# Expert stage: first products with a 512-column operand, gate factors from short operations

## What was changed

From tile 48 on, the two products that use the hi weights are one matmul with hi and lo activations side by side (512 columns, two halves of a bank); the product with the lo weights is added to the first half. ScalarE copies the second half to SBUF, VectorE adds the two halves, and ScalarE takes gelu of the sum in SBUF. The gate one-hots come from 16 operations on 128 elements a group, each with a bf16 source and one or two float32 columns as operands, where there were two wide operations with two tensor sources. Index and gate columns are now float32; some buffers move.

```diff
+WIDE_FROM = 48
...
+                    if i >= WIDE_FROM:
+                        for k in range(KD):
+                            pe.matmul(ps(bank, 1).rearrange("p (q t) -> p q t", q=2), u[0][:, k * P:(k + 1) * P], hT[:, :, k, :],
+                                      start=(k == 0), stop=False, skip_group_check=True)
+                            mm = pe.matmul(ps(bank, 1)[:, 0:T], u[1][:, k * P:(k + 1) * P], hT[:, 0, k, :], start=False,
+                                           stop=(k == KD - 1), skip_group_check=True)
+                        mm.then_inc(chunks_done, 1)
+                        return
...
                 def onehots(g):
-                    buf, t = g % 2, slice(4 * g, 4 * g + 4)
+                    buf = g % 2
                     if g >= 2:
                         vec.wait_ge(onehots_used, base + g - 1)
-                    vec.tensor_tensor(ij_onehot[:, buf], bcast(bcast(iota_half, 1, 4), 1, 2), bcast(routes[:, 0:2, t], 3, P),
-                                      ALU.is_equal).then_inc(*own.next())
-                    done()
-                    vec.tensor_tensor(gate_onehot[:, buf], bcast(ij_onehot[:, buf, 0], 1, 3), bcast(routes[:, 2:5, t], 3, P),
-                                      ALU.mult).then_inc(*own.mark(onehots_made))
+                    for q in range(4):
+                        t = 4 * g + q
+                        vec.tensor_scalar(j_onehot[:, buf, q, :], iota_half, routes[:, 1, t:t + 1], None, ALU.is_equal).then_inc(
+                            *own.next())
+                        for p in range(3):
+                            vec.tensor_scalar(gate_onehot[:, buf, p, q, :], iota_half, routes[:, 0, t:t + 1],
+                                              gate_parts[:, p, t:t + 1], ALU.is_equal, ALU.mult).then_inc(
+                                *(own.mark(onehots_made) if q == 3 and p == 2 else own.next()))
+
+                def add_halves(i):
+                    vec.wait_ge(small_out, wide_before + i - WIDE_FROM + 1)
+                    vec.tensor_tensor(hid[:, i % 3, :], small_sum, ps(HIDDEN_BANKS[i % 4], 1)[:, 0:T], ALU.add).then_inc(*own.mark(summed))
...
                     if i + 3 < 2 * NK:
                         lower_tile(first_u + i + 3)
+                    if WIDE_FROM <= i < NK:
+                        add_halves(i)
...
+                def small_half(i):
+                    if wide_before + i > WIDE_FROM:
+                        act.wait_ge(summed, wide_before + i - WIDE_FROM)
+                    if i >= 3:
+                        act.wait_ge(hid_stored[i % 3], stored_by(d0, i - 3))
+                    act.wait_ge(chunks_done, first_u + i + 1)
+                    act.activation(small_sum, ps(HIDDEN_BANKS[i % 4], 1)[:, T:2 * T], ACT.Copy).then_inc(small_out, 1)
+
+                def wide_hidden(i):
+                    act.wait_ge(summed, wide_before + i - WIDE_FROM + 1)
+                    act.activation(hid[:, i % 3, :], hid[:, i % 3, :], ACT.Gelu).then_inc(gelu_done, 1)
...
-                    if i < NK:
+                    if i < WIDE_FROM:
                         hidden(i)
+                    elif i < NK:
+                        small_half(i)
+                        if i > WIDE_FROM:
+                            wide_hidden(i - 1)
+                        if i == NK - 1:
+                            wide_hidden(i)
```

More of the change, by code:

```diff
@@ L335, in build @@
         rstd = lasting.take(16)
+        misc_at = lasting.at
         misc = lasting.take(512)
         norm_cols = misc[:, 128:128 + KD * (2 * 4 + 4)]
+        small_sum = misc[:, 228:228 + T]
         rounded = nc.alloc_sbuf_tensor_at("rounded", [P, 2 * KD * T + 2 * SPLIT * SLOT], F32R,
@@ L346, in build @@
         ring_lo = split_parts.take(SPLIT, SLOT)
-        halves = nc.alloc_sbuf_tensor_at("halves", [P, 5120], BF16, offset=SB_AT + 4 * pair_at)
-        half_parts = Memory(halves, 0, 5120)
-        ij_onehot = half_parts.take(2, 2, 4, P)
+        halves = nc.alloc_sbuf_tensor_at("halves", [P, 4096], BF16, offset=SB_AT + 4 * pair_at)
+        half_parts = Memory(halves, 0, 4096)
+        j_onehot = half_parts.take(2, 4, P)
         gate_onehot = half_parts.take(2, 3, 4, P)
@@ L354, in build @@
         full = Memory(sb, pair_at + 2560, 512).take(2, T)
[L355 to L358, removed]
+        routes = Memory(sb, pair_at + 2048, 512).take(2, T)
+        gate_parts = Memory(sb, pair_at + 3328, 768).take(3, T)
+        small = nc.alloc_sbuf_tensor_at("small", [P, P], BF16, offset=SB_AT + 4 * (misc_at + 4))
+        iota_half = Memory(small, 0, P).take(P)
         hid_back = Memory(sb, pair_at, 1024).take(4, T)
@@ L389, in build @@
         gates_placed = sem("gates_placed")
+        summed, small_out = sem("summed"), sem("small_out")
         gelu_done, multiplied = sem("gelu_done"), sem("multiplied")
@@ L1004, in gates @@
                         for p in range(3):
-                            mm = pe.matmul(ps(4 + buf, 1)[:, q * P:(q + 1) * P], ij_onehot[:, buf, 1, q, :],
+                            mm = pe.matmul(ps(4 + buf, 1)[:, q * P:(q + 1) * P], j_onehot[:, buf, q, :],
                                            gate_onehot[:, buf, p, q, :], start=(q == 0 and p == 0), stop=(p == 2),
@@ L1829, in rooted @@
                 done()
-            top8, sum8 = misc[:, 256:264], misc[:, 264:272]
+            top8, sum8 = misc[:, 100:108], misc[:, 108:116]
             def vec_mla(a, phase):
@@ L2386, in take_routes @@
                 def take_routes():
-                    rest = a["rest"]
+                    rest, parts_ = a["rest"], gate_parts
+                    half = gate_onehot[:, 1, 0].rearrange("p a b -> p (a b)")[:, 0:T]
                     vec.wait_ge(psum_for_vec, psum_v.up())
@@ L2391, in take_routes @@
                     g = ps(1, 1)[:, 0:T]
-                    vec.tensor_copy(routes[:, 2, :], g).then_inc(*own.next())
+                    vec.tensor_copy(half, g).then_inc(*own.next())
                     done()
-                    vec.tensor_tensor(rest[:, 0, :], g, routes[:, 2, :], ALU.subtract).then_inc(*own.mark(vec_served))
+                    vec.tensor_copy(parts_[:, 0, :], half).then_inc(*own.next())
                     done()
-                    vec.tensor_copy(routes[:, 3, :], rest[:, 0, :]).then_inc(*own.next())
+                    vec.tensor_tensor(rest[:, 0, :], g, parts_[:, 0, :], ALU.subtract).then_inc(*own.mark(vec_served))
@@ L2397, in take_routes @@
                     done()
-                    vec.tensor_tensor(rest[:, 1, :], rest[:, 0, :], routes[:, 3, :], ALU.subtract).then_inc(*own.next())
+                    vec.tensor_copy(half, rest[:, 0, :]).then_inc(*own.next())
                     done()
-                    vec.tensor_copy(routes[:, 4, :], rest[:, 1, :]).then_inc(*own.next())
+                    vec.tensor_copy(parts_[:, 1, :], half).then_inc(*own.next())
+                    done()
+                    vec.tensor_tensor(parts_[:, 2, :], rest[:, 0, :], parts_[:, 1, :], ALU.subtract).then_inc(*own.next())
@@ L2413, in apply_gates @@
+                def add_halves(i):
+                    vec.wait_ge(small_out, wide_before + i - WIDE_FROM + 1)
+                    vec.tensor_tensor(hid[:, i % 3, :], small_sum, ps(HIDDEN_BANKS[i % 4], 1)[:, 0:T], ALU.add).then_inc(*own.mark(summed))
+                wide_before = (NK - WIDE_FROM) * peers_before[phase]
                 def apply_gates(i):
@@ L2749, in act_mixers @@
                 hi_to(end["mix_out"] + 2)
-            sum8_ = misc[:, 264:272]
+            sum8_ = misc[:, 108:116]
             def act_cross(a):
```

## The program it belongs to

```python
def peer_ffn(x, w_q, sub_keys, u, v):
    q = (xb @ w_q).reshape(PEER_TOKEN_BLOCK, PEER_HEADS, 2, PEER_HALF)
    s = jnp.einsum('thcd,hckd->thck', q, sub_keys).astype(jnp.float32)
    ...
    top_s, pos = lax.top_k(cand_s, PEER_TOPK)
    eidx = jnp.take_along_axis(cand_i, pos, axis=-1)
    gate = jax.nn.softmax(top_s, axis=-1).astype(xb.dtype)
    h = jax.nn.gelu(jnp.einsum('thkd,td->thk', u[eidx], xb), approximate=False)
    return jnp.einsum('thk,thkd->td', gate * h, v[eidx])
```

## Baseline

| | before |
|---|---|
| median of three runs (range) | 2674.02 us (2672.93 to 2675.98) |
| profiled execution: own time, span | 2675.73 us, 2673.8 us |
| busy: TensorE, VectorE, ScalarE, GpSimd | 2502.3, 2002.8, 1107.6, 295.2 us |
| chain that ended last: TensorE, VectorE | 56%, 30% |
| of the chain: equality L2407, multiplication L2410 | 5%, 8% |
| first products L982, 256 columns, x6144 | 775.2 us busy, 0.126 us each |
| second products L1029, 512 columns, x3072 | 697.5 us busy, 0.227 us each |
| VectorE on two 128x256 f32 tiles (L2415) | 417 ns |

### Its profile

One profiled execution on the slowest core, in us unless ns is written; L12 is line 12 of the kernel. 1 busy time (PEld: TensorE's weight loads), 2 busy tenths in 40 slices (PEclk: granted clock), 3 DMA queues, 4 the chain that ended last, 5 costly groups with the idle time before them and its releaser, 6 DMA issues.

```text
span 2673.8 us, 41581 instructions
## 1 busy us (share of the span) xinstructions
PE 2502.3 (94%) x16494; PEld 2249.2 (84%) x16494; DVE 2002.8 (75%) x3049; ACT 1107.6 (41%) x1660; POOL 295.2 (11%) x122
## 2 busy tenths in 40 slices
PE   7998999999999999698999999999999698898999
PEld 7877998999988888567998999988888587787987
DVE  6568797999867766748797999866766766555675
ACT  3341344444454554120344444445455253334333
POOL 0000595000000000000495000000000102000000
PEclk9998999999999999779999999999999899898999
DMA  6544676666677777322676666677777441144545
GB/s 219 172 134 139 195 212 192 185 189 185 201 242 260 236 241 242 117 79 95 195 212 196 180 187 187 199 247 255 243 241 242 120 140 49 63 127 125 168 149 173
DMA packets 201425, 483.65 MB, mean 181 GB/s; under 512 B 24080, under 2 KB 93712, under 8 KB 200720
## 3 DMA queue, kind: packets, MB, share of 16 engines
q1 hardware_dynamic: 197632, 472.42, 57.2%
q10 hardware_dynamic: 3600, 8.57, 0.9%
HBM read 446.30 MB, written 34.60 MB: 180 GB/s over the span
## 4 chain that ended last, share of the span: by engine, by line
PE 56%; DVE 30%; POOL 5%; DMA 4%; ACT 3%; issue 2%; ACTq 0%; DVEq 0%; SPq 0%
PE psum L1029 26%; PE psum L805 19%; DVE rounded L1475 9%; DVE halves L2410 8%; DVE halves L2407 5%; POOL rounded L778 5%; PE psum L982 4%; DMA sb<-in_u_turned 3%; PE psum L1139 1%; DVE rounded L1471 1%; ACT rounded L2828 1%; ACT rounded L2492 1%; DVE sb L1510 1%; PE psum L1107 1%; PE psum L1105 1%
## 5 line engine op out<-in xcount | busy, mean ns | idle before, releaser
L1475 DVE TENSOR_TENSOR rounded<-sb,rounded 128x1024 fp32r<-128x1024 f32 (+3 forms) x696 | 813.0, 1174 | 409.6 <-ACT rounded L2828 231.4
L2828 ACT ACTIVATE rounded<-sb 128x1024 fp32r<-128x1024 f32 x512 | 542.7, 1060 | 788.6 <-PE psum L1029 333.2
L982 PE MATMUL psum<-rounded 128*128 128x256 f32 x6144 | 775.2, 285 | 14.4 <-POOL rounded L778 14.2
L982 PEld LDWEIGHTS psum<-rounded 128*128 128x128 f32 x6144 | 748.1, 192 | 18.0 <-POOL rounded L778 18.0
L1029 PE MATMUL psum<-rounded,weights 128*128 128x512 f32 x3072 | 697.5, 389 | 1.7 <-DVE weights L2419 1.3
L1029 PEld LDWEIGHTS psum<-rounded,weights 128*128 128x128 f32 x3072 | 576.4, 188 | 122.2 <-issue 2.9
L805 PE MATMUL psum<-rounded 128*128 128x256 f32 (+1 forms) x3924 | 599.5, 315 | 43.0 <-DVE rounded L1475 34.5
L805 PEld LDWEIGHTS psum<-rounded 128*128 128x128 f32 x3924 | 548.9, 197 | 90.8 <-DVE rounded L1475 28.3
L778 POOL TENSOR_TENSOR rounded<-sb,rounded 128x1024 fp32r<-128x1024 f32 x96 | 268.8, 2815 | 1178.0 <-ACT rounded L2828 1177.5
L2492 ACT ACTIVATE rounded<-sb 128x1024 fp32r<-128x1024 f32 (+2 forms) x222 | 206.8, 943 | 326.4 <-PE psum L805 206.5
L2410 DVE TENSOR_TENSOR halves<-halves,small 128x1536 bf16<-128x1536 bf16 x128 | 225.0, 1758 | 4.4
(11 more groups left out here) (366 smaller groups left out, 1521.4 us busy)
## 6 DMA issues: line engine op xcount, KB each, us to landing
sb<-in_u_turned SPq DMA_DIRECT2D x256, 512.0 KB, 4.0
sb<-in_peer_v SPq DMA_DIRECT2D x256, 512.0 KB, 3.5
hidden<-sb SPq DMA_DIRECT2D x256, 128.0 KB, 4.0
sb<-hidden SPq DMA_DIRECT2D x256, 128.0 KB, 3.4
sb<-in_ret_w_in SPq DMA_DIRECT2D x48, 512.0 KB, 3.9
sb<-in_ffn_w_up SPq DMA_DIRECT2D x40, 512.0 KB, 4.0
sb<-in_peer_w_q SPq DMA_DIRECT2D x32, 512.0 KB, 3.9
sb<-in_ffn_w_down SPq DMA_DIRECT2D x22, 512.0 KB, 4.2
```

The source lines that it names most:

```text
L982: mm = pe.matmul(ps(bank, 1)[:, 0:T], u[p][:, k * P:(k + 1) * P], hT[:, q, k, :], start=(k == 0 and w == 0), stop=(k == KD - 1 and w == 2))
L1475: vec.tensor_tensor(ring_lo[0:k, part, 0:wide], ring[0:k, slot, 0:wide], ring_hi[0:k, part, 0:wide].bitcast(F32), ALU.subtract).then_inc(c ...
L2828: act.activation(ring_hi[:, n % SPLIT, :], ring[:, n % RING, :], ACT.Copy).then_inc(tile_hi, 1)
```

## A guess before measuring

VectorE, busy 119.04 of 120 us, was taken to lead: +0.77 us a group, 49 us over 64 groups, plus 4 us for 12 tiles; twice, +106 us, less TensorE's 2 us, about 2778 us, range 2712 to 2850.

## Measured

Change in run time: +4.1%.

The kernel with the change takes 2784.65 us (2781.72 to 2790.54, 4 runs) against 2673.47 us of the kernel before in the same comparison: a ratio of 1.0414, 95% interval 1.0393 to 1.0434, slower by 111 us. (One correction to the description above: three tiles of parts are kept, not four.)

A forecast was written before the change was run, and what follows sets the result against it.

The forecast's parts named there:

- The direction and the mechanism: Gate-group tiles: VectorE leads and its round grows by 0.77 us a group; slower, chance 0.85.
- The price of the short operations: Sixteen gate operations on VectorE: 2.8 to 3.9 us a group, middle 3.35 taken, replacing wide operations at 2.92.
- The strongest rival: VectorE's run of sixteen hides fixed parts, about 0.1 us each; TensorE sets the pace, about 2630 us; faster, chance 0.12.
- TensorE's saving: First-product tiles: about 0.2 us saved a tile, but TensorE waits for VectorE, so only each phase's last five gain.
- the five tiles behind the last group: Last five first-product tiles of each phase: TensorE's saving shows only there, 2 us together.

## Afterwards

### Why the prediction was right, and where it was off

**The direction and the mechanism were right.** Slower was forecast, 2778 us within 2712 to 2850; 2784.65 us came out. The main cause is VectorE's own time in the stretch where the gate groups are built: its round grew from 4.06 to 4.80 us a group, with no idle time in it. That is +0.74 us against a forecast of +0.77, and the first products grew by 49.4 and 49.5 us in the two expert phases, 98.9 us of the 111. TensorE waited 113.3 us for the gate operations, where it had waited 11.6. Both parts of the change cause it: with the short operations alone the kernel took 2727.23 us (+54), with the wide products and additions alone 2735.69 us (+62).

**The price of the short operations was right, in part by luck.** It was put together from other stages: a fixed part of about 134 ns start to start with one column operand, 58 ns more for a second, and for 128 bf16 elements between nothing and the 68 ns that float32 elements cost. The middle of these bounds is 168 and 226 ns; measured are 163 and 223. The sixteen take 3.34 us a group against a forecast of 3.35, where the two wide operations that they replace took 2.92. That streaming in bf16 lies in the middle was shown by no row of the kernel before; it was taken without a reason, and that it fits, at about 30 of the 163 ns, is luck. The direction did not hang on it: at the lower bound, 2.8 us, a group with its addition still came out 0.2 us longer. The Trainium skill, "VectorE: DVE Perf Modes", The perf-mode tier table, states that such an operation on bf16 in SBUF runs at twice its float32 rate; the measured pace agrees, with about 0.23 ns an element against 0.53, an estimate that takes the fixed part from the float32 rows. The same page of the Trainium skill, in the section on the TRN2 errata, states that a fixed latency is paid between instructions, so that many small tiles pay it each time; here 4 x 0.134 + 12 x 0.192 = 2.8 us of the 3.34 us are fixed parts, the second operand's 58 ns among them, an estimate from the float32 rows.

**The strongest rival did not occur.** It had the fixed part of short operations hidden in a run of sixteen, at 0.1 us each, a price that no row gave, and the kernel at 2630 us. Within a run of sixteen the four operations of a token take 0.83 us start to start, 0.21 us each: no more is hidden than the 80 ns by which neighbours in a run of four overlapped elsewhere before.

**TensorE's saving was rightly put off the path, but mis-sized.** In a tile, eight pairs of 256-column matmuls, 0.126 us each, become eight 512-column ones of 0.227 us, which was to give 0.2 us. The 0.126 us is busy time over count of all tiles, and the 512- and 256-column matmuls, which now alternate, were given the paces of each alone. With VectorE relieved of half the short operations, a wide tile took 2.87 us (2.82 by those paces) and a narrow one 2.96 (3.02 by those paces): the gain is 0.09 us. So even with VectorE out of the way the wide products brought little: 2652.49 us, against 2659.03 with three 256-column matmuls, with intervals that overlap. The forecast for the faster side was too hopeful by that.

**What the prediction left out is the end of the first products.** It took the five tiles behind the last group as a gain of 2 us. Instead the second products, which nobody touched, took 354.5 and 354.0 us instead of 350.0 and 348.4, 10 us in all. TensorE there waited 3.16 and 3.04 us for the last gelu, where it had waited 0.2, and behind the wait its granted clock was 0.50, or 1.2 GHz, for a few microseconds; the waits make about 6 of the 10 us, the clock about 4, an estimate. Gelu now comes behind an addition, which stands in VectorE's program behind the lowering (taking the remainder) of a later tile, which waits for that tile's transfer. With the short operations alone the second products took 350.0 and 348.4 us, as before; with additions and gelu moved ahead of the later tile's work for the last three tiles, 353.4 and 349.1 us. In the first of these phases a wait of 2.0 us and a lower clock behind it remain; why that gelu still comes late was not tried.

**The sum came out close because two small errors cancel in part.** Forecast were 104 us, all of it in the first products; measured are about 99 there, and 10 at the start of the second products, which were put at nothing.

### What to carry to other kernels

An operation of many elements with broadcast operands can beat many short ones, as here 2.92 us beat 3.34: count start to start, with the fixed part once for each instruction and, in these rows, 58 ns more for a second column operand. When two engines are busy 118 and 119 of 120 us, a saving on one that is paid for on the other can lengthen the round by the whole payment, as it did here. When an engine takes over a step in a chain of buffers, look at the last tile of the loop as well: there the step stands behind work for the next loop, and whoever waits for the freed buffer waits for that too.

### What was not expected of the hardware

The duration of one record is no measure of the pace. The record of a short operation with one operand lasts 0.27 us in the profile of the whole change, 0.23 with the short operations alone, and 0.65 in the profile with additions and gelu moved ahead at the end, yet a run of four takes 0.83 us start to start in all three. Two lines of the last one:

```profile
561.08 0.64 DVE L2424 TENSOR_SCALAR halves<-small,sb 128x128 bf16<-128x128 bf16 x1
...
561.90 0.65 DVE L2424 TENSOR_SCALAR halves<-small,sb 128x128 bf16<-128x128 bf16 x1
```

The first pair of a tile of wide products starts 0.43 us before the next pair, the later ones 0.35.

After the wait at the start of the second products the clock granted to TensorE fell for a short time: in the kernel with the change the window that holds the 3.16 us wait shows a mean of 0.83 over 10 us (it was 1.00 in the 46 us before), so part of it ran at 1.2 GHz instead of 2.4, and the longest second-product matmul took 763 ns instead of 467:

```profile
786.00:796.00 10.00, 6.84 (x25) 5.19 (x24) 5.38 (x9) 4.43 (x10) 0.00 (x0) 0.83 0.86 278
```
